# Two of four column blocks of the FFN's output added to x by VectorE out of PSUM, instead of by a copy and an adding transfer

### What does this kernel compute?

```python
# x: (1, 256, 2048) f32, D_FF = 5632
x = x + 0.5 * swiglu(rmsnorm(x, norm_ffn1), w1_gate, w1_up, w1_down)
h = rmsnorm(x, norm_mix)
...                                   # latent attention and RWKV-7 heads, from h
x = x + concat(o_mla, o_rwkv) @ w_out
x = x + 0.5 * swiglu(rmsnorm(x, norm_ffn2), w2_gate, w2_up, w2_down)
x = x + sigmoid(rmsnorm(x, norm_ple) @ w_ple_gate) * (p @ w_ple_proj)

def swiglu(h, w_gate, w_up, w_down):
    return (silu(h @ w_gate) * (h @ w_up)) @ w_down
```

### What was edited?

In each pass the down results of column blocks 2 and 3 are no longer copied and added by a transfer. VectorE reads the two banks, multiplies by 0.5 and adds to x in SBUF in one instruction. Block 2 is updated at the end of the last down block's step, behind the split of block 12 and the sums T; block 3 at the head of the next pass, ahead of that step's split. TensorE waits for these updates (x_updated) where it waited for the copies. Blocks 0 and 1 keep copy and adding transfer, and each has an xs buffer to itself. The last chunk's updates of blocks 2 and 3 wait for no transfer.

```diff
--- before.py
+++ after.py
@@ -347,7 +347,7 @@
         h_dram = nc.dram_tensor("h_scratch", [P, TT * COLS], F32, kind="Internal").ap()
         tok_ready, tok_hi, tok_lo = map(sem, ("tok_ready", "tok_hi", "tok_lo"))
         p_done, s1_ready, combined = map(sem, ("p_done", "s1_ready", "combined"))
-        x_evac, x_added = sem("x_evac"), [sem(f"x_added{k}") for k in range(2)]
+        x_updated, x_evac, x_added = sem("x_updated"), sem("x_evac"), [sem(f"x_added{k}") for k in range(2)]
         vec, pool_chain, zero_row = sem("vec"), sem("pool_chain"), sem("zero_row")
         z_evac, lora_stored, zero_stored = sem("z_evac"), sem("lora_stored"), sem("zero_stored")
         z_stored, z_shifted = sem("z_stored"), sem("z_shifted")
@@ -521,7 +521,11 @@
 
         def evacs(f, i, j):
 
-            return 4 * ((NFF - 1) * f + i) + j + 1
+            return 2 * ((NFF - 1) * f + i) + j + 1
+
+        def updates(f, i, j):
+
+            return 2 * ((NFF - 1) * f + i) + j - 1
 
         def steps(f, i, k):
 
@@ -565,7 +569,7 @@
                 if v % 2 == 0:
                     for out in (OUT_11, OUT_21, OUT_12, OUT_22):
                         if v == 0 and out == OUT_12 and i:
-                            pe.wait_ge(x_evac, evacs(f, i - 1, 3) + 4 * it)
+                            pe.wait_ge(x_updated, updates(f, i - 1, 3) + 2 * it)
                         for kk in range(2):
                             ins = eight_products(m, out, kk, v == 0 and kk == 0, v == 6 and out == OUT_22 and kk == 1)
                     ins.then_inc(block_used, 1)
@@ -606,7 +610,7 @@
                     last_h_turn(pe, f)
                 if last:
                     if j < 2:
-                        pe.wait_ge(x_evac, evacs(f, i - 1, 2 + j))
+                        pe.wait_ge(x_updated, updates(f, i - 1, 2 + j))
                     else:
                         pe.wait_ge(banks_read, (READ_OUT, READ_GATE)[f] - 4 + j - 1)
                     banks = (4 + 2 * (j % 2), 5 + 2 * (j % 2))
@@ -631,7 +635,7 @@
 
         def pe_pass(pe, f, i, it=0, turn_next=False):
             if i:
-                pe.wait_ge(x_evac, evacs(f, i - 1, 2) + 4 * it)
+                pe.wait_ge(x_updated, updates(f, i - 1, 2) + 2 * it)
             pe_units(pe, f, i, it)
             down(pe, f, i, it, turn_next=turn_next)
 
@@ -716,10 +720,10 @@
         def down_out(act, f, i, j, it=0):
 
             act.wait_ge(block_used, FFN_BASE[f] + PAIRS + 12 * i + PAIRS + j + 1 + 12 * it)
-            adds = 2 * ((NFF - 1) * f + i) + j // 2
+            adds = (NFF - 1) * f + i
             if adds:
-                act.wait_ge(x_added[j % 2], 16 * adds + 32 * it)
-            nc.scalar.activation(xs[:, j % 2, :, :], PS[:, 2 * j:2 * j + 2, :], ACT.Copy, scale=0.5).then_inc(x_evac, 1)
+                act.wait_ge(x_added[j], 16 * adds + 16 * it)
+            nc.scalar.activation(xs[:, j, :, :], PS[:, 2 * j:2 * j + 2, :], ACT.Copy, scale=0.5).then_inc(x_evac, 1)
 
         def token_hi(act, f, p):
 
@@ -741,15 +745,13 @@
 
             n = FFN_BASE[f] + PAIRS + 12 * i
             for s in range(12):
-                if s == 0 and i:
-                    down_out(act, f, i - 1, 3, it)
                 if s in (0, 2, 4, 6):
                     forms_hi(act, n + s + 1, it)
                 if s == 7:
                     first_sum(act, f, i, it)
                 if s == 8:
                     silu(act, f, i, it)
-                if s >= 9:
+                if s in (9, 10):
                     down_out(act, f, i, s - 9, it)
                 split_hi(act, n + s + 2, it)
                 if s == 4:
@@ -780,7 +782,6 @@
             with act.Fori(0, NFF - 3) as it:
                 act_pass(act, f, 1, it)
             act_pass(act, f, NFF - 2, turn_next=True)
-            down_out(act, f, NFF - 2, 3)
             for s in range(4):
                 split_hi(act, B + FFN_BLOCKS - 4 + s + 2)
             xT_parts_hi(act, 2 * f + 1, range(4))
@@ -843,16 +844,19 @@
             nc.vector.tensor_tensor(last_hT_lo[:, :, :].rearrange(banks, b=2), PS[:, 0:2, :],
                                     f32(last_hT_hi[:, :, :]).rearrange(banks, b=2), ALU.subtract).then_inc(hT_ready, 1)
 
-        def update_x(dve, n, j, factor, it=0):
+        def update_x(dve, n, j, factor, banks, done, it=0):
 
             dve.wait_ge(block_used, n + 1 + 12 * it)
-            b = 4 + 2 * (j % 2)
-            nc.vector.scalar_tensor_tensor(x[:, :, j * COLS:(j + 1) * COLS], PS[:, b:b + 2, :], factor,
-                                           x[:, :, j * COLS:(j + 1) * COLS], ALU.mult, ALU.add).then_inc(banks_read, 1)
+            nc.vector.scalar_tensor_tensor(x[:, :, j * COLS:(j + 1) * COLS], PS[:, banks[0]:banks[1] + 1, :], factor,
+                                           x[:, :, j * COLS:(j + 1) * COLS], ALU.mult, ALU.add).then_inc(done, 1)
+
+        def vector_out(dve, f, i, j, it=0):
+            update_x(dve, FFN_BASE[f] + PAIRS + 12 * i + PAIRS + j, j, 0.5, (2 * j, 2 * j + 1), x_updated, it)
 
         def last_out(dve, f, B, j):
-            dve.wait_ge(x_added[j % 2], 32 * (NFF - 1) * (f + 1) - 16 * (j < 2))
-            update_x(dve, B + FFN_BLOCKS - 4 + j, j, 0.5)
+            if j < 2:
+                dve.wait_ge(x_added[j], 16 * (NFF - 1) * (f + 1))
+            update_x(dve, B + FFN_BLOCKS - 4 + j, j, 0.5, (4 + 2 * (j % 2), 5 + 2 * (j % 2)), banks_read)
 
         def token_sums(dve, f, p):
 
@@ -890,6 +894,8 @@
 
             n = FFN_BASE[f] + PAIRS + 12 * i
             for s in range(12):
+                if s == 0 and i:
+                    vector_out(dve, f, i - 1, 3, it)
                 if s == 8:
                     combine_up(dve, f, i, it)
                 if i or s:
@@ -910,6 +916,8 @@
                     hidden(dve, f, i, it)
                     if not turn_next:
                         h_turn(dve, f, i + 1, it)
+                if s == 11:
+                    vector_out(dve, f, i, 2, it)
                 if turn_next and s == 10:
                     last_hT_part_lo(dve, f)
 
@@ -938,6 +946,7 @@
             with dve.Fori(0, NFF - 3) as it:
                 dve_pass(dve, f, 1, it)
             dve_pass(dve, f, NFF - 2, turn_next=True)
+            vector_out(dve, f, NFF - 2, 3)
             split_lo(dve, B + FFN_BLOCKS - 3)
             for s in range(3):
                 split_lo(dve, B + FFN_BLOCKS - 2 + s)
@@ -1430,12 +1439,12 @@
         def pool_add_x(pool, f):
 
             for i in range(NFF - 1):
-                for j in range(4):
+                for j in range(2):
                     pool.wait_ge(x_evac, evacs(f, i, j))
                     if i:
-                        pool.wait_ge(x_added[j % 2], 16 * (2 * ((NFF - 1) * f + i - 1) + j // 2 + 1))
-                    pool.dma_start(x[:, :, j * COLS:(j + 1) * COLS], xs[:, j % 2, :, :], accum_op=ALU.add).then_inc(
-                        x_added[j % 2], 16)
+                        pool.wait_ge(x_added[j], 16 * ((NFF - 1) * f + i))
+                    pool.dma_start(x[:, :, j * COLS:(j + 1) * COLS], xs[:, j, :, :], accum_op=ALU.add).then_inc(
+                        x_added[j], 16)
 
         def pool_aux(pool):
 
@@ -2362,7 +2371,7 @@
                         dve.wait_ge(p_hi, 1)
                         nc.vector.tensor_tensor(hT_lo[:, 0:2, :], PS[:, 0, :].rearrange("p (k s) -> p k s", k=2), f32(hT_hi[:, 0:2, :]),
                                                 ALU.subtract).then_inc(p_ready, 1)
-                update_x(dve, WOUT + 4 * j + 3, j, 1.0)
+                update_x(dve, WOUT + 4 * j + 3, j, 1.0, (4 + 2 * (j % 2), 5 + 2 * (j % 2)), banks_read)
             split_lo(dve, PROJ + 1)
             xT_parts_lo(dve, 2, range(2))
             split_lo(dve, PROJ + 2)
```

### What does the profiler show before the change?

The page is one execution under the profiler, slowest core; times in us unless marked ns, Lnnn a source line. Parts: engine busy times, 40 slices in busy tenths (PEclk is TensorE's granted clock), DMA queues, the critical chain, the costliest instruction groups (busy, mean ns, idle before and its releaser), DMA issues.

```text
span 2009.2 us, 28838 instructions
## 1 busy us (share of the span) xinstructions
PE 1968.8 (98%) x11016; PEld 1619.8 (81%) x11016; DVE 1522.9 (76%) x1364; ACT 1069.9 (53%) x1043; POOL 235.4 (12%) x190
## 2 busy tenths in 40 slices
PE   8999999999999999999898999999999999999999
PEld 6778778888888889888777888778887888887887
DVE  5978888788787855756788547977888888887664
ACT  4655555555554555855344346555555555555553
POOL 0000000000000000344533000000000000000000
PEclk9999999999999999999999999999999999999999
DMA  7688788877888766667312555688877888788854
GB/s 248 210 253 242 233 250 254 251 238 235 257 261 252 224 178 221 195 188 228 119 45 71 173 188 169 217 261 253 250 233 227 271 251 241 238 251 252 242 176 147
DMA packets 229035, 436.67 MB, mean 217 GB/s; under 512 B 12806, under 2 KB 32898, under 8 KB 228956
## 3 DMA queue, kind: packets, MB, share of 16 engines
q1 hardware_dynamic: 189116, 361.48, 53.7%
q0 software_dynamic: 25440, 53.09, 13.4%
q10 hardware_dynamic: 14400, 20.98, 3.1%
HBM read 374.42 MB, written 16.00 MB: 194 GB/s over the span
## 4 chain that ended last, share of the span: by engine, by line
PE 79%; DVE 10%; DMA 7%; ACT 2%; issue 2%; SPq 0%; DVEq 0%; ACTq 0%
PE PS L471 13%; PE PS L472 13%; PE PS L473 13%; DMA raw<-in_w_gate 7%; PE PS L538 6%; PE PS L540 6%; PE PS L539 6%; PE PS L555 5%; PE PS L556 5%; PE PS L557 5%; PE PS L1684 3%; DVE wlo L431 3%; DVE t_lo L458 2%; ACT t_hi L453 2%; DVE T L443 1%
## 5 line engine op out<-in xcount | busy, mean ns | idle before, releaser
L431 DVE TENSOR_TENSOR wlo<-raw,whi 128x2048 fp32r<-128x2048 f32 (+2 forms) x338 | 733.1, 2169 | 265.6 <-PE PS L473 246.2
L422 ACT ACTIVATE whi<-raw 128x2048 fp32r<-128x2048 f32 (+2 forms) x338 | 603.5, 1791 | 256.5 <-PE PS L473 143.8
L538 PE MATMUL PS<-whi,xT_hi 128*128 128x512 f32 x768 | 302.5, 394 | 5.0 <-issue 3.2
L540 PE MATMUL PS<-whi,xT_lo 128*128 128x512 f32 x768 | 300.5, 391 | 0.0
L539 PE MATMUL PS<-wlo,xT_hi 128*128 128x512 f32 x768 | 299.6, 390 | 0.0
L471 PE MATMUL PS<-whi,hT_hi 128*128 128x512 f32 x680 | 267.7, 394 | 1.5 <-DVE G L801 1.0
L473 PE MATMUL PS<-whi,hT_lo 128*128 128x512 f32 x680 | 265.0, 390 | 0.0
L472 PE MATMUL PS<-wlo,hT_hi 128*128 128x512 f32 x680 | 264.9, 390 | 0.0
L453 ACT ACTIVATE t_hi<-T 128x2048 fp32r<-128x2048 f32 x80 | 153.4, 1917 | 196.6 <-DVE T L448 196.6
L1437 POOL DMA_DIRECT2D x_resid<-xs x80 | 96.1, 1202 | 1195.2 <-ACT xs L722 1168.8
L458 DVE TENSOR_TENSOR t_lo<-T,t_hi 128x2048 fp32r<-128x2048 f32 x80 | 183.3, 2292 | 53.0 <-ACT t_hi L453 53.0
(11 more groups left out here) (384 smaller groups left out, 2776.4 us busy)
## 6 DMA issues: line engine op xcount, KB each, us to landing
raw<-in_w_up SPq DMA_DIRECT2D x176, 512.0 KB, 5.5
raw<-in_w_gate SPq DMA_DIRECT2D x176, 512.0 KB, 6.5
raw<-in_w_down SPq DMA_DIRECT2D x88, 1024.0 KB, 5.1
x_resid<-xs POOLq DMA_DIRECT2D x80, 512.0 KB, 9.4
raw<-in_w_in SPq DMA_DIRECT2D x28, 1024.0 KB, 5.7
raw<-in_w_out SPq DMA_DIRECT2D x16, 1024.0 KB, 5.1
raw<-in_w_ple_gate SPq DMA_DIRECT2D x16, 1024.0 KB, 5.2
h_scratch<-h_quads ACTq DMA_DIRECT2D x20, 512.0 KB, 5.9
```

Source lines behind the costliest of these rows:

```text
L422: nc.scalar.activation(whi[:, n % WHI, a:wd], raw[:, n % RAW, a:wd], ACT.Copy).then_inc(hi_ready, 1)
L431: nc.vector.tensor_tensor(wlo[:, n % WLO, a:wd], raw[:, n % RAW, a:wd], f32(whi[:, n % WHI, a:wd]), ALU.subtract).then_inc(lo_ready, 1)
L538: nc.tensor.matmul(PS[:, bank, :], a, whi[:, n % WHI, c], start=first, stop=False)
L540: return nc.tensor.matmul(PS[:, bank, :], b, whi[:, n % WHI, c], start=False, stop=last)
```

### How long did it take before?

| | |
|---|---|
| median of three runs | 2008.17 us (2005.13 to 2008.56) |
| the profiled execution, its own time | 2011.02 us |
| its span | 2009.2 us |
| granted TensorE clock, mean | 0.997 |
| TensorE (PE) busy | 1968.8 us, 98% |
| VectorE (DVE) busy | 1522.9 us, 76% |
| ScalarE (ACT) busy | 1069.9 us, 53% |
| GpSimd (POOL) busy | 235.4 us, 12% |
| DMA, weights' queue (q1) | 361.48 MB, 53.7% of 16 engines' span |
| DMA, GpSimd's queue (q0) | 53.09 MB, 13.4% |
| copies xs<-PS (ACT) | x80, 82.2 us busy, 1028 ns each |
| adding transfers x_resid<-xs | x80, 512 KB each, 9.4 us from issue to landing |

### Faster or slower?

New time over old: 1.0056, so slower.

The kernel after takes 2017.89 us (median of four runs, 2017.39 to 2018.73), beside 2006.88 us for the kernel before on the same chip (2005.13 to 2008.56): ratio 1.0056, 95% interval 1.004 to 1.0072, slower by 11.0 us.

A forecast was written before the change was run, and what follows sets the result against it. The prediction took TensorE to bound the kernel where the change acts. Stands at 18 pass boundaries of 1.1 us add 20 us, fewer waits take 6 us off: +14 us, so 2022 us, range 2014 to 2030.

The forecast's parts named there:

- the split behind the updates: VectorE at the pass boundary: the split that began at 321.28 slips by 2 us, but has several us of room.
- The update of block 3: Head of the next pass: follows until about 323.3, before TensorE needs banks 6 and 7, 2.7 us after its start.
- What was given back: TensorE's waits for t_lo and wlo: its later start and lighter DMA remove part of them, 6 us off.
- The bound: Work taken off ScalarE or DMA queues gives back at most TensorE's waits, about 0.5 us for each of 20 passes.
- The strongest way to the other side: Last down block: lighter DMA, freer ScalarE let T finish early; stall 0.3 us (5 us), 9 us back: 2004 us.

### Why was the forecast right, and which term was too small?

The forecast was 2022 us (2014 to 2030), slower; 2017.9 us were measured.

**The main cause: TensorE stands at every pass boundary for an update that VectorE reaches late.** VectorE executes in program order. In the last down block of a pass it first splits the next weight block (2.29 us), then forms the sums T (1.22, 0.69 and 0.69 us), and only then adds block 2 to x (1.22 us), while TensorE needs that block's banks for the next pass. (The sums are of weight tiles; t_hi and t_lo are the two parts they are split to, as whi and wlo are those of a weight block.) The forecast put this at 1.1 us for each of 18 boundaries, 20 us. In the trace of the kernel after such a boundary loses 1.08 us; the last of the 18 loses 3.7 us, as a late load made the stand longer and the granted clock fell to 0.50 for some 3 us behind it. With the update moved ahead of T and nothing else changed, the kernel takes 1997.2 us instead of 2017.9: 20.7 us, 1.15 for each boundary. With the order of VectorE left alone and TensorE's wait moved six matmuls later, to the first write of the bank in question, it takes 2000.2 us. Both all but remove the stand, and both land below the kernel before (2007.8 us beside them).

**VectorE's added work is not the cause.** It does 2.44 us more in each pass (two updates of 1.22 us), and its busy share rose from 76% to 78%. In the two kernels without the stand it does all of that and they are still 8 to 11 us faster than the kernel before. The forecast held that the split behind the updates would slip into free room, and that t_hi would come earlier as ScalarE's copy is gone; in the trace VectorE's wait for t_hi fell from 26.6 us to 9.8 us in 100 to 700 us, and TensorE's waits for t_lo fell from 5.2 to 2.1 us over the span. The update of block 3 was in time too, as the forecast had it: it ended at 322.28 us, and TensorE came to its banks 12 matmuls behind 321.28 us, at about 324.0.

The Trainium skill's page "VectorE: DVE Perf Modes", in its section on the TRN2 errata, gives 120 cycles and one for each element at 0.96 GHz for an operation out of PSUM, an estimate of 1.19 us for 1024 elements; the trace has 1.218 us, which agrees within 3%.

**What was given back was sized too small.** The forecast bounded it by TensorE's waits, about 0.5 us for each of 20 passes or 10 us, and took 6 us off, for lighter DMA and TensorE's later start. With 20.7 us lost and 11.0 us measured, 9.7 us were given back (10.6 us, where each kernel is taken beside the kernel before of its own call). So the sum came to +11.0 us instead of +14. The bound held, or nearly so; the share taken of it was too small. The cause is the adding transfers: the kernel before, with 40 of its 80 left out and every copy of ScalarE kept, took 1998.3 us beside 2007.8, and its passes are as short as those of the kernel with the update ahead of the sums, which has two copies less in each (568.8 and 569.1 us for nine).

The traces show how. One load of w_gate in each pass is issued about 23.7 us after the pass's row s<-PS (ScalarE, once in each pass), the same in every kernel. The transfers of blocks 2 and 3 start around it, at 22 to 25 and 28 to 29 us, and it lands at 37.3 us; without them it lands at 32.5 us (means of the first FFN). VectorE cannot form the second sums behind the boundary before that, so T starts at 37.3 us on average instead of 34.2 us. TensorE has some room: in the kernels that keep the transfers it stood for wlo and t_lo behind these sums in the passes where T started at 36.6 us or later, and in no others. By the starts of its matmuls these stands add up to 12.2 us in the 18 passes of the kernel before and to nothing at that place in the kernel after. The column of waits shows less (8.9 us before and 2.1 us after for these products, over the whole span), as it counts from the modelled end of a matmul and leaves out the slow start behind a stand. The distances from pass to pass agree: they average 63.95 us in the kernel before and 63.22 us with the update ahead of the sums, 13.2 us for 18 of them. This execution of the kernel before was 3 to 4 us longer than the medians, so both figures are above the 9.7 us.

The Trainium skill's page "DMA: Bandwidth & Descriptors", section "SWDGE vs HWDGE vs iDMA", says that adding transfers have to go through GpSimd's software path, and that inside a DMA engine this path and the hardware path feed different internal queues which are served in turn. By that rule, a large adding transfer takes turns from weight loads that started earlier. The trace agrees as far as it goes: the load in question took 13.6 us beside the two transfers and 8.7 us without them, and the median load of w_gate landed in 4.8 us after the change and in 6.5 us before. In what order the DMA engines served the queues, no run here shows.

**ScalarE is not what made the difference.** With four buffers for its copies in the first FFN and all transfers kept, nothing was won (2010.0 us beside 2007.4): VectorE was ready for the sums at 34.3 us instead of 35.5, but the load landed at 37.3 us as before. In the kernel with the update ahead of the sums, 20 transfers of the same size that nobody waited for, in the first FFN, made the load late again. They started at 24.5 and 28 to 29 us, and it landed at 36.2 us on average; T started at 36.6 us or later in only three of nine passes, which lost 3.5 us of the 3.7 by which the passes grew.

**What stays open.** By the medians these 20 transfers cost 1.6 us, with ranges that overlap, and not the 4 to 6 expected. Why the load landed 1 us earlier beside them than in the kernel before was not tested: the first of each two started up to 2 us later than the one it stands for, and they had another source and target.

**The strongest way to the other side did not come.** It needed VectorE to finish T earlier and cut the stand to 0.3 us. It did not, and where the loads were in time it could not: VectorE's start in the last down block is set by TensorE's release of the wlo buffer, with the same wait of 3.15 us ahead of the split after the change (at 315.13 us) as before it:

```profile
315.91 2.29 DVE L431 TENSOR_TENSOR wlo<-raw,whi 128x2048 fp32r<-128x2048 f32 x1 [3.15 <-PE PS L473]
```

T ended 0.29 us before TensorE's next pass could begin in both kernels, so lighter DMA or a freer ScalarE did not pull the update forward. The other half of that way, nearly all waits for split weights given back, did come.

### What carries over to other kernels?

When an eviction moves to another engine, price its place in that engine's program and not only its duration: 1.2 us of work with ample idle time around it cost 20.7 us, since it stood behind 2.6 us of work that nobody needed yet and the full engine waited for it. Put what releases the bottleneck first, or put the wait at the first instruction that touches the buffer. Before giving up such a change as slower, look for the gain hidden beneath: here the same change with two lines in another place is 10.6 us faster than the kernel before. And what a late load costs depends on the room behind it: the same load, two to four us late, cost nothing in the passes where T still started in time.

### What was not expected of the hardware?

An adding transfer of 512 KB within SBUF moves no weights, yet leaving out 40 of them, 6% of the engines' time by the queue's share (13.4% before, 7.8% without them), saved 9.5 us and brought the median load of w_gate from 6.5 to 5.1 us. Without them the passes come out evenly (63.1 us, again and again, but for the first ones and one last one of an FFN), with them they scatter from 63.1 to 65.4 us.

A stand of TensorE costs a little more than its gap: the second matmul after it started 0.33 us behind the first instead of 0.23, at a granted clock of 1.00 between 321 and 323 us. And one stand cost much more. After 2.18 us between two starts, the granted clock fell to 0.50 (1.2 GHz) some 1.3 us after TensorE had gone on, and the matmuls started 0.43 us apart for 3.4 us. The 17 other stands of that execution, of 1.1 to 1.4 us between starts, and the longest in the FFNs' passes of the kernel before, 1.67 us, had no such fall behind them.
